# Eight opening tiles of u rows that serve all 32 tokens of a core, in a layer with an expert retrieval

### What does this kernel compute?

```python
def peer_ffn(h, w_pq, sub_keys, u_tab, v_tab):
    K = PEER_TOPK                      # 16
    q = (h @ w_pq).reshape(Bsz, S, PEER_HEADS, 2, PEER_KEY_HALF)
    s = jnp.einsum('bshcd,hcnd->bshcn', q, sub_keys).astype(jnp.float32)
    v1, i1 = lax.top_k(s[..., 0, :], K)
    v2, i2 = lax.top_k(s[..., 1, :], K)
    cand = (v1[..., :, None] + v2[..., None, :]).reshape(Bsz, S, PEER_HEADS, K * K)
    top, pos = lax.top_k(cand, K)
    expert = (jnp.take_along_axis(i1, pos // K, axis=-1) * N_KEYS
              + jnp.take_along_axis(i2, pos % K, axis=-1))
    gate = jax.nn.softmax(top, axis=-1)
    ...
    def one_block(args):
        xt, et, gt = args
        u = u_tab[et]
        act = jax.nn.gelu(jnp.einsum('td,tkd->tk', xt, u))
        return jnp.einsum('tk,tkd->td', gt * act, v_tab[et])
```

### Which lines change?

The first 8 of the 32 tiles (`FIRST`, all of the first choice block) take another way. Their 128 u rows each are transposed on PE (`tr`) and copied by ACT, and PE makes the dots of all 128 rows with all 32 tokens (`pd`, folded by `fo`); ACT takes the gelu. `ga` compares each of the 32 tiles of picks with the 1024 picks of the first block, on ACT or DVE, and `gm` has PE add the gates of equal picks per token onto the first block's row; the gate sum multiplies the gelu of the dot. A later pick that is found in the first block gets its u row skipped (`uf`, `rest_u`), and its weight is set to zero. Among the first block's picks it is now the first of equal ones that keeps its v row. The other 24 tiles keep DVE's dot and are compared among themselves (`same`, now with 3 buffers instead of 5, and `mg` on PE). `exp` is a step of its own; the masks are made before the gathers instead of after the eighth.

```diff
@@ -88,14 +88,17 @@
 gate*2 ssm turn gate turn*2 gate turn*2 ssm turn gate ssm gate turn gate*2 turn gate*3 carry gate*2 carry ssm
 carry*2 gate*2 carry q_lat gate carry*2 q_lat gate carry u_T q_lat_T q_nope*2 bu q_nope row q_nope bu gate bu*2
 kv*2 q_rope gate kv cx fold kv q_rope glu*2 kr kr_fold kv_T glu*2 q_rope_T q_abs kv_T q_abs fold kr_T q_abs
-proj_s*2 q_abs proj_s*2 scores proj_s*2 probs_T*2 out_lat*2 proj_s out_lat*2 value*4 fold proj_a*2 proj_s
-proj_a*2 own proj_a gains proj_a*11 gains mix_T out*16 norm h_T h_rep peer*4 gains*2 peer*2 keys peer*3 spread
-peer keys line peer*3 spread peer keys line peer*2 spread keys line spread line dot*3 same*2 dot*5 gelu flag dot
-weigh same dot*3 same dot*3 flag same dot take dot gelu dot turned put weigh same dot*2 flag same dot*3 same dot
-gelu dot*2 flag weigh same dot*2 take turned dot same put dot*2 flag same vrow*4 dot vrow*2 same flag same vrow
-gelu same flag take turned weigh vrow same put same flag vrow*2 same take turned same flag put vrow same*2 flag
-vrow same take turned same flag put vrow same*2 flag vrow same take turned same flag put vrow same*2 flag vrow
-same take turned same flag put same*2 flag take turned put vrow*16 norm
+proj_s*2 q_abs proj_s*2 scores proj_s*2 probs_T*2 out_lat*2 proj_s out_lat*2 value*4 fold proj_a*2 proj_s proj_a*2
+own proj_a gains proj_a*11 gains mix_T out*16 norm h_T h_rep  peer*4 gains*2 peer*2 keys exp peer*3 spread peer
+keys line ga*2 exp ga*2 peer*3 spread gm*4 ga*6 gm*2 uf peer keys line gm*2 ga*2 exp gm*2 ga*2 uf peer*2 spread
+gm*2 uf ga*2 gm*2 keys line ga*2 exp uf gm*2 tr ga tr pd ga tr gm*2 spread line pd fo uf gm*2 uf dot ga*2 uf tr pd
+fo dot ga*2 uf gm*2 tr pd fo dot ga*2 uf gm*2 tr pd fo dot ga*2 uf gm*2 tr pd fo dot ga*2 uf gm*2 tr pd fo dot ga*2
+uf gm*2 pd fo dot gm*2 fo dot gelu dot same weigh dot same mg dot flag take dot flag same mg turned dot flag dot
+flag put same mg dot same mg dot gelu same mg dot flag weigh same mg dot flag same mg dot flag mg take same dot
+flag turned same mg vrow dot put same mg vrow dot same flag mg vrow dot same mg vrow dot gelu same flag mg vrow*2
+take weigh same mg turned vrow put same flag mg vrow*2 same mg take vrow same flag mg turned vrow put same mg vrow
+same flag mg vrow same mg take vrow same flag mg turned vrow put same mg vrow same flag mg flag mg take turned put
+vrow*16 norm
...
@@ -177,22 +180,30 @@
 TILES = PAIRS * PER
 HALF_T = TILES // 2
-PIECES = [(n, h) for n in range(TILES) for h in range(n // HALF_T, 2)]
+FIRST = PER
+REST = TILES - FIRST
+QUARTER = P * FIRST // 4
+PIECES = [(n, h) for n in range(FIRST, TILES) for h in range(n // HALF_T, 2)]
 PIECE = {x: q for q, x in enumerate(PIECES)}
-SAME = 5
+SAME = 3
+AHEAD = 4
 NEXPERT = NKEY * NKEY
 FAR = 4.0 * NEXPERT
-SWEPT_BY_VECTOR = {n for n in range(11, TILES, 2)}
+SWEPT_BY_VECTOR = {n for n in range(17, TILES, 2)}
+FIRST_BY_VECTOR = {8, 9, *range(20, TILES)}
 def sweep(n, h):
-    return max(P * (n + 1) - P * HALF_T * h, 0), P * HALF_T
+    return max(P * (n + 1), P * HALF_T * h), P * HALF_T * (h + 1)
 SWEEPS = [x for x in PIECES if sweep(*x)[0] < sweep(*x)[1]]
 SWEPT = {x: 1 + sum((y[0] in SWEPT_BY_VECTOR) == (x[0] in SWEPT_BY_VECTOR) for y in SWEEPS[:q])
          for q, x in enumerate(SWEEPS)}
+FIRST_SWEPT = {n: sum((m in FIRST_BY_VECTOR) == (n in FIRST_BY_VECTOR) for m in range(1, n + 1))
+               for n in range(1, TILES)}
+GROUPS = 2 + (TILES - HALF_T) // 4
...
@@ -264,7 +275,10 @@
         bc_in = at("bc_in", 160, [P, 4, STILES, 16])
         b_in, c_in = bc_in[:, 0:2], bc_in[:, 2:4]
         z_own = at("z_own", 160, [P, STILES, 2, TO])
-        same = [at(f"same{i}", kib, [P, P * HALF_T]) for i, kib in enumerate((80, 88, 160, 144, 198.5))]
+        same = [at(f"same{i}", kib, [P, P * HALF_T]) for i, kib in enumerate((160, 198.5, 72))]
+        seen = [at(f"seen{i}", 80 + 4 * i, [P, P * FIRST]) for i in range(AHEAD)]
+        flipped = [at(f"flipped{i}", kib, [P, KC, P]) for i, kib in enumerate((72, 144))]
+        dots = [at(f"dots{i}", 70 + i / 2, [P, P]) for i in range(2)]
...
+        own_g = at("own_g", 168, [P, TILES, TO])
+        own_w = at("own_w", 144, [P, REST, TO])
+        sum_w = at("sum_w", 206.5, [P, TILES, TO])
...
+        flip_bank = [acc[x % 2] if x < 12 else [*acc, *kvb][x % 4] for x in range(4 * FIRST)]
+        def flip_free(x):
+            before = [y for y in range(x) if flip_bank[y] is flip_bank[x]]
+            return before[-1] + 1 if before else 0
+        fold_bank, gelu_bank = small[(USE["norm", 1] + 1) % 2], small_of(("norm", 1))
+        dot_bank = [bub[1], fold_bank]
...
+                elif kind == "ga":
+                    n = rest[0]
+                    if n == 0 or n in FIRST_BY_VECTOR:
+                        continue
+                    w = slice(0, P * min(n, FIRST))
+                    act.wait_ge(s_pick, 2 * (n // PER) + 2)
+                    if n == 1:
+                        act.wait_ge(s_lined, 2)
+                        act.wait_ge(s_later, 1)
+                    if n >= AHEAD:
+                        act.wait_ge(s_added, n - AHEAD + 1)
+                    act.activation(seen[n % AHEAD][:, w], picks[:, w], ACT.Square,
+                                   bias=pick_m[:, n // PER, n % PER:n % PER + 1], scale=2.0).then_inc(s_near, 1)
+                    act.wait_ge(s_near, FIRST_SWEPT[n])
+                    act.activation(seen[n % AHEAD][:, w], seen[n % AHEAD][:, w], ACT.Relu, bias=1.0, scale=-1.0,
+                                   accum_out=count[:, n, 1:2]).then_inc(s_seen["A"], 1)
+                elif kind == "tr":
+                    i = rest[0]
+                    if i >= 2:
+                        act.wait_ge(s_made, i - 1)
+                    for c in range(4):
+                        m = 4 * i + c
+                        act.wait_ge(s_flip, m + 1)
+                        act.activation(flipped[i % 2][:, 4 * c:4 * c + 4, :].rearrange("p c s -> p (c s)"),
+                                       flip_bank[m][:], ACT.Copy).then_inc(s_flipped, 1)
+                elif kind == "pd":
+                    i = rest[0]
+                    act.wait_ge(s_made, i + 1)
+                    if i >= 2:
+                        act.wait_ge(s_folded, i - 1)
+                    act.activation(dots[i % 2][:], dot_bank[i % 2][:, 0:P], ACT.Copy).then_inc(s_dots, 1)
+                elif kind == "fo":
+                    if rest[0] == FIRST - 1:
+                        act.wait_ge(s_folded, FIRST)
+                        act.activation(sum_w[:, 0:FIRST, :].rearrange("p n t -> p (n t)"),
+                                       gelu_bank[:, 0:FIRST * TO], ACT.Gelu_apprx_tanh).then_inc(s_first_gel, 1)
...
             for g, (w, b, i) in enumerate(GATHERS):
-                if g == PER:
-                    step(pool.iota(later[:], [[1, P]], P, -1, allow_small_or_imprecise_dtypes=True))
-                    step(pool.tensor_scalar(later[:], later[:], float(P), None, ALU.is_ge))
-                    pool.memset(count[:], 0.0).then_inc(s_later, 1)
+                n = PER * b + i
                 if w == "v":
-                    pool.wait_ge(s_keep, (PER * b + i) // 2 + 1)
+                    pool.wait_ge(s_keep, n // 2 + 1)
+                elif n >= FIRST:
+                    pool.wait_ge(s_new, (n - FIRST) // 2 + 1)
                 elif i == 0:
                     pool.wait_ge(s_idx, b + 1)
                 if g >= SLOTS:
                     w0, b0, i0 = GATHERS[g - SLOTS]
-                    if w0 == "u":
-                        pool.wait_ge(s_dot, PER * b0 + i0 + 1)
+                    n0 = PER * b0 + i0
+                    if w0 == "v":
+                        pool.wait_ge(s_vused, n0 + 1)
+                    elif n0 < FIRST:
+                        pool.wait_ge(s_flip, 4 * n0 + 4)
                     else:
-                        pool.wait_ge(s_vused, PER * b0 + i0 + 1)
+                        pool.wait_ge(s_dot, n0 - FIRST + 1)
...
+                    rows_of = rest_u if w == "u" else rest_of
+                    at_ = bass.IndirectOffsetOnAxis(ap=rows_of[:, n:n + 1], axis=0)
...
+                elif kind == "ga":
+                    n = rest[0]
+                    mine = pick[:, n // PER, n % PER:n % PER + 1]
+                    if n % PER == 0:
+                        dve.wait_ge(s_pick, 2 * (n // PER) + 2)
+                    if n == 0:
+                        dve.wait_ge(s_lined, 2)
+                        dve.wait_ge(s_later, 1)
+                    if n >= AHEAD and (n < FIRST or n in FIRST_BY_VECTOR):
+                        dve.wait_ge(s_added, n - AHEAD + 1)
+                    if n < FIRST:
+                        w = slice(P * n, P * (n + 1))
+                        dve.scalar_tensor_tensor(seen[n % AHEAD][:, w], picks[:, w], mine, earlier[:], ALU.is_equal,
+                                                 ALU.mult, accum_out=count[:, n, 0:1]).then_inc(s_first, 1)
```

(173 more changed lines are left out.)

64 lines of the change are left out of this document (43 added, 21 removed).

### What does the profiler show before the change?

The page is one execution under the profiler, slowest core; times in us unless marked ns, Lnnn a source line. Parts: engine busy times, 40 slices in busy tenths (PEclk is TensorE's granted clock), DMA queues, the critical chain, the costliest instruction groups (busy, mean ns, idle before and its releaser), DMA issues. The chain is left out here.

```text
span 604.5 us, 6886 instructions; the slowest of 8 cores (601.1 to 604.5 us)
## 1 busy us (share of the span) xinstructions
PE 443.9 (73%) x2584; PEld 189.6 (31%) x2584; DVE 255.2 (42%) x716; ACT 180.5 (30%) x262; POOL 197.5 (33%) x250
## 2 busy tenths in 40 slices
PE   0799779989899979786676558686305646899495
PEld 0544234347454335362110012354201101233042
DVE  6840000038796010100000020677899899696002
ACT  3601113100311253210010002211298998593000
POOL 2299898700055200000000000023554666432310
PEclk9999979999799989798865657777657575999889
DMA  8999999999999999999999999999999999999991
GB/s 249 321 337 334 337 334 333 336 338 335 341 332 334 339 338 339 339 325 341 342 340 341 341 327 339 346 330 329 333 320 328 336 333 331 328 327 336 332 328 73
DMA packets 28178, 196.83 MB, mean 326 GB/s; under 512 B 3886, under 2 KB 4014, under 8 KB 4311
## 3 DMA queue, kind: packets, MB, share of 16 engines
q1 hardware_dynamic: 18432, 131.89, 65.0%
q0 software_dynamic: 9216, 63.14, 31.4%
q10 hardware_dynamic: 498, 1.37, 0.8%
HBM read 200.10 MB, written 0.26 MB: 331 GB/s over the span
## 5 line engine op out<-in xcount | busy, mean ns | idle before, releaser
L1574 PE MATMUL bank<-same,own_w 128*32 128x512 f32 (+3 forms) x288 | 58.8, 726 | 42.6 <-DVE own_w L1175 19.1
L786 POOL DMA_INDIRECT extra<-in_experts,idx x16 | 24.0, 1500 | 198.3 <-DVEq L1157 178.7
L1305 PE MATMUL bank<-ring,hT 128*128 128x512 f32 x128 | 59.2, 619 | 1.8 <-DMA ring<-in_stream 1.8
L1293 PE MATMUL bank<-ring,hT 128*32 128x512 f32 x376 | 52.5, 657 | 8.2 <-DMA ring<-in_stream 7.5
L673 ACT ACTIVATE same<-picks,pick_m 128x2048 f32<-128x2048 f32 (+13 forms) x34 | 49.9, 1495 | 14.2 <-PE bank L1574 14.1
L679 ACT ACTIVATE same<-same 128x2048 f32<-128x2048 f32 (+13 forms) x34 | 47.7, 1402 | 0.3
L913 DVE TENSOR_TENSOR ssm_m<-bank,bb_rows 128x512 f32<-128x512 f32 x16 | 10.3, 684 | 67.6 <-PE bank L1395 67.5
L1574 PEld LDWEIGHTS bank<-same,own_w 128*32 128x32 f32 x288 | 13.1, 124 | 78.0 <-issue 47.1
L1169 DVE SCALAR_TENSOR_TENSOR extra<-extra,h_rep 128x2048 f32<-128x2048 f32 x16 | 36.0, 2284 | 0.1
L1169 DVE SCALAR_TENSOR_TENSOR ring<-ring,h_rep 128x2048 f32<-128x2048 f32 x16 | 35.9, 2284 | 0.0
L786 POOL DMA_INDIRECT ring<-in_experts,idx x16 | 25.5, 1592 | 30.8 <-issue 26.8
(11 more groups left out here) (338 smaller groups left out, 770.2 us busy)
## 6 DMA issues: line engine op xcount, KB each, us to landing
ring<-in_stream SPq DMA_DIRECT2D x93, 1024.0 KB, 23.8
extra<-in_stream SPq DMA_DIRECT2D x29, 1024.0 KB, 32.1
x<-in_x SPq DMA_DIRECT2D x2, 1024.0 KB, 8.2
bc_in<-in_ssm_bc SPq DMA_DIRECT2D x1, 1024.0 KB, 15.9
keysT<-in_keysT ACTq DMA_DIRECT2D x1, 1024.0 KB, 11.3
ring<-in_kr SPq DMA_DIRECT2D x1, 512.0 KB, 23.5
ring<-in_experts,rest_of POOLq DMA_INDIRECT x18, 13.8
extra<-in_experts,idx POOLq DMA_INDIRECT x16, 15.6
```

Of the source, the lines that this page charges most:

```text
L786: pool.indirect_dma_start(out=slot(g)[:], out_offset=None, in_=a["experts"], in_offset=at_).then_inc(s_gath[g % SLOTS], 16)
L1293: last = pe.matmul(o, source[stage](k), w[:, 512 * j:512 * (j + 1)], start=p == 0, stop=p == parts - 1)
L1305: last = pe.matmul(o[t][:], hT[:, 4 * p + j, t * P:(t + 1) * P], w[:, 512 * j:512 * (j + 1)], start=p == 0 and j == 0, stop=p == 3 and j == 3)
L1574: last = pe.matmul(bub[h][32 * j:32 * (j + 1), c:512], own_w[:, n, :], same[PIECE[n, h] % SAME][:, 512 * j + c:512 * (j + 1)], start=n == ...
```

### How fast was the old version?

| | |
|---|---|
| time, median of 3 runs | 606.47 us (606.16 to 606.82) |
| the profiled execution's own time | 606.33 us |
| its span on the slowest core | 604.5 us (eight cores: 601.1 to 604.5) |
| busy: PE, DVE, ACT, POOL | 73%, 42%, 30%, 33% of the span |
| HBM read | 200.10 MB, 331 GB/s over the span |
| instructions | 6886 |
| chain that ended last | ACT 5%, PE 5%, issue 5%, DMA 5%, POOL 4%, DVE 4% |

### Faster or slower?

Run time went up by 3.2%.

| | before | after |
|---|---|---|
| time, median of 4 runs each on the same chip | 606.32 us (605.37 to 606.82) | 625.26 us (624.84 to 626.70) |
| profiled execution: time, span of the slowest core | 606.33, 604.5 us | 624.84, 623.0 us |
| bytes on the gather queue, slowest core | 63.14 MB | 61.50 MB |
| busy: PE, DVE, ACT, POOL | 443.9, 255.2, 180.5, 197.5 us | 480.6, 246.3, 191.2, 189.3 us |
| instructions | 6886 | 8118 |

The change makes the kernel 3.2% slower: the ratio is 1.0319, 95% interval 1.0301 to 1.0336.

What follows compares the result with a forecast made beforehand. The prediction took the DMA engines to bound the kernel: 606.5 us, less 4.5 for u rows left out, plus 1 for a thin spot, gave 603.0 us, within 601.0 to 608.5; faster had chance 0.72.

Steps and rivals of the forecast that it cites:

- What bounds it: Where the change acts, DMA engines, busy 0.99 and 1.00, set the end; gathered bytes and whether the queue runs dry count.
- Bytes: On the gather queue, about 182 repeated u rows of later tiles fall away: 1.5 MB, 4.5 us at 0.33 MB per us.
- The cost of a tile on PE: Each opening tile's 16 transposes on PE, at 387 ns each, take 6 us, against 3.2 us in which the queue delivers one.
- most of that is hidden by what is already queued: Opening tiles' slots free later than with dots, but a gather lands 15.1 us after issue, so queued gathers hide most.
- 1 us for a thin spot: Allowance in the gather queue for the later release of the opening tiles' slots: 1 us added to the time.
- the 10 to 20 us that were forecast: Slots of the opening tiles were to come free up to some 10 to 20 us later than with the dots.
- The strongest way to the other side: Opening tiles, 8 to 9 us each on PE and ACT, hold gathers 15 to 22; queue empty 9 us, 611 us; slower 0.20.
- stand 15 us or more before their gather: Flags for the later u tiles were said to need only choices that are made at least 15 us before their gather.
- work that DVE gets: DVE loses eight dots of 2.28 us; it and ACT, which loses sweeps, both get compares 1024 wide instead.

### Why was the prediction wrong?

The prediction was 603.0 us and faster by half a per cent: 4.5 us of DMA time saved, about 1 us lost. Measured: 625.3 against 606.3 us.

- **What bounds it: right.** Before, the DMA engines were at 0.99 to 1.00 around the change, so bytes count, and so does every moment in which their queue is empty. After, they were empty for 22.3 us between 440 and 490 us; less 5.0 us for bytes saved this is 17.3 of the 18.5 us by which the span grew.
- **Bytes: right in size.** 182 rows or 1.5 MB of u were forecast to fall away; the queue moved 1.64 MB less on the slowest core, and 1.47 to 1.62 MB less core by core. With all u rows read again and all else kept, the empty time stayed at 22.9 us and the kernel took 630.3 us; that supports the price of 5 us but does not fix it, as the slowest core of that run had a lower clock.
- **The cost of a tile on PE: wrong, but not the fatal term.** The transposes were put at 6 us a tile, 16 times the 387 ns that one 128x128 product of the kernel before lasts on average. Products overlap: the same row of that profile has 48 of them busy for 9.8 us, 204 ns each, which would have given 3.3 us. They took 1.97 us at the full clock, but the whole step of an opening tile, with products, folds and gate merges, took 4.25 us, on a PE with no gap, against 3.2 us in which the DMA queue delivers a tile. The eight dots on DVE that this replaces took 2.28 us each.
- **The term that failed: "most of that is hidden by what is already queued", and 1 us for a thin spot.** The first transposes start at 436 us behind the last key product and the products that follow it in PE's order, and the 22nd gather went out 24.4 us later than before, more than the 10 to 20 us that were forecast. The 15.1 us from a gather's issue to its landing were taken as a cushion for each gather. They are one cushion for all: gathers 15 and 16 came 8 and 9.5 us late, the next 17, and from there on the queue was empty or nearly so, with DMA shares of 0.32 to 0.69 from 450 to 490 us. The strongest way to the other side had been named, with an empty queue of 9 us and 611 us; it was that way, with 22 us: mis-sized by more than half.
- **Flags need only choices that "stand 15 us or more before their gather": no cushion either.** GpSimd waited 9.4 us for the flags of tiles 16 and 17, and 15.1 us in one piece once the slots were free on landing. The compares they need were done; the DVE step that makes the flags stood behind the last choice block, whose product stood behind three tiles of transposes in PE's queue.

**Main cause.** The gather queue ran dry because the work of the opening tiles on PE and ACT, the transposes above all, stands between a tile's landing and the next gather into its slot, and ahead of the last choice block from which flags, dots and compares follow. With 4 of 16 transposes and 1 of 4 copies left, and all waits and flags kept, the step fell from 4.25 to 2.94 us, the empty time from 22.3 to 7.3 us, and the time to 610.6 us, a ratio of 1.0063 against 1.0319: four fifths of the loss.

It acts in more than one place. With the slots of the opening tiles free on landing, and not only once they are transposed, the kernel still took 618.8 us, ratio 1.0205; with the gathers' wait for flags of repeated u rows gone too, 619.2. The first hole was closed then, and 8.6 us opened between 530 and 560 us, where gathers waited for flags of v rows and for the last dots. Those hang on compares on ACT that start at 490 us, instead of 437 us as before, and run without a gap to 536. Their start is set by DVE: they stand behind a gelu that needs the dots of the second eight tiles, and DVE, once the last choice block has come, makes one such dot every 4.87 us, as two of the new compares with the first block (1.27 us each) stand between two dots (2.29 us). That step, too, is longer than the 3.2 us of the queue. It was 4.9 us in the run with a quarter of the transposes as well, and there PE came to wait for DVE. The prediction counted these compares as work that DVE gets and did not price what they do between two dots; no run took them away.

Order is the smaller part, as far as was tried: with the transposes spread out among the last choice steps the ratio was 1.0272, at a clock that made each step 5.02 us, and with the last choice block moved ahead of two of the tiles it was 1.0403.

One sum holds for the changed kernel and its six variants: the median of the kernel before on that chip, plus the empty DMA time of the profiled core from 440 to 560 us, less 5 us where u rows are skipped. For the changed kernel it gives 606.3 + 22.4 - 5 = 623.7 us (625.3 measured); with all u rows read 629.1 (630.3); with the slots free on landing 616.6 (618.8), with both 617.0 (619.2); with a quarter of the transposes 609.0 (610.6); with the last choice block moved ahead 625.1 (627.3), with the transposes spread out 618.7 (618.6). It says that the loss is time in which the queue is empty; who emptied it is told by the waits and the runs.

The Trainium skill, Trainium Architecture — The Big Picture, section "Inside one NeuronCore", says that each engine runs its own instruction stream and meets the others only through semaphores. The trace agrees: the flag step on DVE needed nothing of the last choice block and still waited 14.57 us, for a product that PE's stream had placed behind transposes.

What stays open: how the loss from the transposes divides between PE's products and ACT's copies, since the quartered run cut both. The trace of the changed kernel tells part of it: from 463 to 486 us PE has no gap and ACT is about half busy, so there PE's own work sets the step, while between 437 and 452 us PE waits 7.7 us for copies that stand behind compares in ACT's order. Open too are what another order would give at full clock, what the compares on DVE cost by themselves, and the 1 to 2 us by which most measured times lie above that sum.

### What carries over to other kernels?

Where a kernel is bound by DMA and gathers go through a ring of slots, price a change by the time from a tile's landing to the release of its slot, on every engine in turn and with what stands ahead of it in each engine's order; a step longer than the queue's time for one tile eats up what is queued and then empties the queue. The time already queued is one cushion for the whole stage, not one for each transfer. Count for a step also what the change puts between two steps on an engine that it seems to relieve: DVE lost eight dots here, and its remaining dots came 4.87 us apart. Moving work from an engine with slack to one that is idle "on average" pays only if that engine is idle between landing and release: 5 us of bytes were saved here and 22 us of queue lost.

### What did the runs show of the hardware?

In the changed kernel PE was at 10.00 of 10 us from 460 to 480 us. The granted clock of TensorE was 0.50 in the first 2 us of it, 0.90 in the next 2 and 1.00 from 464 us on; from 470 to 480 us all eight cores had PE full at 1.00. In the run with the transposes spread out, on another chip, it was 0.81 in three stretches of 10 us in a row on the slowest core, also where they are cut into pieces of 2 us, and 0.81 on all eight cores from 450 to 460 us, all with PE at 10.00 of 10. That is neither the full level nor the half; the 16 transposes took 2.33 us instead of 1.97 and a step 5.02 instead of 4.25. In the run that read all u rows, cores 4 and 5 were at 0.81 from 470 to 480 us with the same step of 5.02 us, and the other six cores at 1.00, each core's time counted from its own start. The Trainium skill, TensorE: Matmul & The Clock Gate, Part 1, states a peak-current limit that takes a die to 13/16 of the clock (0.8125) once three of its cores run dense matmuls. The 0.81 of the run with the transposes spread out agrees with it. The changed kernel's own profile shows no fall to it, and in the run that read all u rows cores 6 and 7, of the same die as 4 and 5, do not show it in that stretch.
